# Moving operands of 258 and 260 columns placed at row distances that are multiples of 64 bytes

## The diff under test

The rows of the moving operands get other distances and starting columns. The normalised tokens `xn_hi`, `xn_lo` become views in rows of 320 columns (1280 bytes) in place of 260; the view starts at column 30, so the 258 columns of the own tokens start at column 32, and the halo two columns before. The rows of `z_hi`, `z_lo` that hold the gated rows and the mix become 272 columns (1088 bytes) apart in place of 258. The key weights are kept in two halves, each in a row of 272 columns; before, both halves lay side by side in a row of 520. Three small tiles move into the region that is freed after the first stage, to make room. The number, order, shapes and waits of the matmuls stay.

```diff
+X_AT, X_ROW, Z_ROW, K_ROW = 32, 32 + NC + 30, 272, 272
+assert X_ROW % 32 == 0 and Z_ROW % 16 == 0 and K_ROW % 16 == 0 and X_AT + NC <= X_ROW
...
-        XNH, XNL = sb("xn_hi", [P, KB, NX], F32R), sb("xn_lo", [P, KB, NX], F32R)
+        XNH, XNL = (sb(n, [P, KB, X_ROW], F32R)[:, :, X_AT - HALO:X_AT - HALO + NX] for n in ("xn_hi", "xn_lo"))
...
-        RX, VX, NW = (sb(n, [P, NX]) for n in ("rstd_own", "mean_square_own", "newton"))
...
-        WKH, WKL = sb("wk_hi", [P, KB, KIF], F32R, first), sb("wk_lo", [P, KB, KIF], F32R, first)
+        WKH, WKL = (sb(n, [P, KB, 2, K_ROW], F32R, first)[:, :, :, 0:KH] for n in ("wk_hi", "wk_lo"))
...
+        RX, VX, NW = (sb(n, [P, NX], F32, first) for n in ("rstd_own", "mean_square_own", "newton"))
...
-        over = sb("over_wk_end", [P, 2 * KB * KIF - 4 * KB * NC])
-        ZH, ZL = sb("z_hi", [P, 2 * KB * NC], F32R), sb("z_lo", [P, 2 * KB * NC], F32R)
+        over = sb("over_wk_end", [P, 2 * KB * 2 * K_ROW - 4 * KB * NC])
+        ZH, ZL = sb("z_hi", [P, 2 * KB * Z_ROW], F32R), sb("z_lo", [P, 2 * KB * Z_ROW], F32R)
...
-        CVH, CVL = (z[:, 0:KB * NC].rearrange("p (k n) -> p k n", k=KB) for z in (ZH, ZL))
-        HGH, HGL = (z[:, KB * NC:].rearrange("p (k n) -> p k n", k=KB) for z in (ZH, ZL))
+        CVH, CVL = (z[:, 0:KB * Z_ROW].rearrange("p (k n) -> p k n", k=KB)[:, :, 0:NC] for z in (ZH, ZL))
+        HGH, HGL = (z[:, KB * Z_ROW:].rearrange("p (k n) -> p k n", k=KB)[:, :, 0:NC] for z in (ZH, ZL))
...
-                    nc.scalar.activation(WKH[:, k, :], WKR[:, k, :], ACT.Copy, scale=small("norm", k)).then_inc(wk_hi, 1)
+                    nc.scalar.activation(WKH[:, k], WKR[:, k, :].rearrange("p (a n) -> p a n", a=2), ACT.Copy, scale=small("norm", k)).then_inc(wk_hi, 1)
...
-                    nc.vector.scalar_tensor_tensor(out=WKL[:, k, :], in0=WKR[:, k, :], scalar=small("norm", k), in1=WKH[:, k, :].bitcast(F32),
+                    nc.vector.scalar_tensor_tensor(out=WKL[:, k], in0=WKR[:, k, :].rearrange("p (a n) -> p a n", a=2), scalar=small("norm", k), in1=WKH[:, k].bitcast(F32),
...
-                    halves = (BK[BANKS[j][0][0]][:, 0:KH], 0, KH), (BK[BANKS[j][1][0]][:, 0:KH], KH, KIF)
-                    for dst, c0, c1 in halves:
+                    for half in range(2):
+                        dst = BK[BANKS[j][half][0]][:, 0:KH]
                         for m, (x, w) in enumerate(((WH, WKH), (WH, WKL), (WL, WKH))):
-                            last = nc.tensor.matmul(dst, x[:, s, k, :], w[:, k, c0:c1], start=(k == 0 and m == 0), stop=(k == KB - 1 and m == 2))
+                            last = nc.tensor.matmul(dst, x[:, s, k, :], w[:, k, half], start=(k == 0 and m == 0), stop=(k == KB - 1 and m == 2))
```

## What the kernel has to compute

```python
xn = rmsnorm(x, norm_w)
proj = xn @ w_in                       # 1024 x 10248, split in 13 parts
q, k, v, i_pre, f_pre, o_pre, z_m, b_g, c_g, x_c, z_c, g_m, g_c = split(proj)
h, C1, n1, m1 = mlstm_chunkwise(q, k * DQK ** -0.5, v, i_pre + b_i, log_sigmoid(f_pre + b_f), C0, n0, m0)
h = rms(h) * head_norm_w * sigmoid(o_pre) * silu(z_m)
y_m = h @ w_proj_m
cv, conv1 = short_conv(c_g * x_c, conv0, conv_w)     # width 3
y_c = (silu(z_c) * b_g * cv) @ w_proj_c
mix = sigmoid(g_m) * y_m + sigmoid(g_c) * y_c
out = rmsnorm(x + mix @ w_out, final_norm_w)
```

## The kernel as it stood

| | before |
|---|---|
| time, median of 3 runs | 515.1 us (514.94 to 515.31) |
| the profiled execution's own time | 517.17 us |
| span of its slowest core | 515.6 us (cores: 512.1 to 515.6) |
| TensorE matmul busy | 504.6 us, 98%, 3831 matmuls |
| VectorE, ScalarE, GpSimd busy | 58%, 46%, 9% |
| granted TensorE clock | 0.992 of 2.4 GHz on that core |
| chain that ended last | PE 95%, DMA 2%, DVE 1% |

### One profiled run, no edit

How to read it: one execution, slowest core, us unless ns; L and a number is a source line. 1 busy time by engine, 2 the same in 40 slices (tenths; PEclk the granted TensorE clock), 3 DMA queues, 4 the chain that set the end, 5 groups by cost and what they waited for, 6 DMA issues and landing times.

```text
span 515.6 us, 10543 instructions; the slowest of 8 cores (512.1 to 515.6 us)
## 1 busy us (share of the span) xinstructions
PE 504.6 (98%) x3831; PEld 486.8 (94%) x3831; DVE 299.9 (58%) x496; ACT 234.8 (46%) x378; POOL 48.9 (9%) x45
## 2 busy tenths in 40 slices
PE   8899999999999999999999999999999999999994
PEld 8899999999998888889999999999999999999994
DVE  3555543355789774351347666876678455658642
ACT  4456575344552323253443555445554446334451
POOL 1160000200045132000000000000000000000031
PEclk9899999999999999999999999999999999999998
DMA  7898664343854243223237554554466555564542
GB/s 194 284 269 290 225 222 163 107 167 97 265 169 139 84 134 112 81 85 118 85 93 243 156 164 139 189 165 130 158 183 214 155 187 171 191 253 164 166 124 83
DMA packets 24694, 85.28 MB, mean 165 GB/s; under 512 B 3388, under 2 KB 4036, under 8 KB 24388
## 3 DMA queue, kind: packets, MB, share of 16 engines
q1 hardware_dynamic: 22196, 76.22, 46.8%
q10 hardware_dynamic: 2304, 7.87, 4.8%
q0 software_dynamic: 144, 0.52, 0.3%
HBM read 82.47 MB, written 2.13 MB: 164 GB/s over the span
## 4 chain that ended last, share of the span: by engine, by line
PE 95%; DMA 2%; DVE 1%; SPq 1%; issue 0%; ACT 0%; POOL 0%; DVEq 0%; ACTq 0%; POOLq 0%
PE bank L978 58%; PE bank L966 15%; PE bank L943 14%; PE bank L990 2%; DMA k_prefix<-first_parts 2%; PE bank L1074 1%; PE bank L1075 1%; PE bank L1073 1%; PE bank L1015 0%; PE bank L1055 0%; PE bank L1079 0%; PE bank L1119 0%; SPq L290 0%; PE bank L1090 0%; SPq L289 0%
## 5 line engine op out<-in xcount | busy, mean ns | idle before, releaser
L588 DVE TENSOR_TENSOR operand_lo<-operand_raw,operand_hi 128x1024 fp32r<-128x1024 f32 x115 | 142.6, 1241 | 110.1 <-ACT operand_hi L393 105.5
L978 PE MATMUL bank<-xn_hi,operand_hi 128*128 128x258 f32 (+1 forms) x640 | 184.0, 287 | 0.0
L978 PE MATMUL bank<-xn_hi,operand_lo 128*128 128x258 f32 (+1 forms) x640 | 181.1, 283 | 0.0
L978 PE MATMUL bank<-xn_lo,operand_hi 128*128 128x258 f32 (+1 forms) x640 | 180.3, 282 | 0.0
L393 ACT ACTIVATE operand_hi<-operand_raw 128x1024 fp32r<-128x1024 f32 x115 | 121.0, 1053 | 42.4 <-PE bank L978 25.4
L978 PEld LDWEIGHTS bank<-xn_hi,operand_hi 128*128 128x128 f32 x640 | 120.6, 188 | 0.7 <-issue 0.2
L978 PEld LDWEIGHTS bank<-xn_lo,operand_hi 128*128 128x128 f32 x640 | 120.7, 189 | 0.3
L978 PEld LDWEIGHTS bank<-xn_hi,operand_lo 128*128 128x128 f32 x640 | 120.4, 188 | 0.0
L943 PE MATMUL bank<-wk_hi,operand_hi 128*128 128x260 f32 x224 | 64.5, 288 | 2.7 <-DVE operand_lo L890 2.7
L943 PE MATMUL bank<-wk_hi,operand_lo 128*128 128x260 f32 x224 | 64.1, 286 | 0.0
L943 PE MATMUL bank<-wk_lo,operand_hi 128*128 128x260 f32 x224 | 64.0, 286 | 0.0
(11 more groups left out here) (248 smaller groups left out, 576.1 us busy)
## 6 DMA issues: line engine op xcount, KB each, us to landing
operand_raw<-blocks SPq DMA_DIRECT2D x104, 512.0 KB, 3.8
token_rows<-tiles_r ACTq DMA_DIRECT2D x14, 512.0 KB, 5.3
operand_raw<-tiles_r SPq DMA_DIRECT2D x14, 512.0 KB, 3.4
operand_raw<-tiles_t SPq DMA_DIRECT2D x11, 512.0 KB, 6.6
q_and_k<-x_own SPq DMA_DIRECT2D x2, 1040.0 KB, 11.6
k_prefix<-first_parts SPq DMA_DIRECT2D x4, 260.0 KB, 5.7
k_prefix<-first_parts SPq DMA_DIRECT2D x2, 520.0 KB, 11.1
operand_raw<-first_parts SPq DMA_DIRECT2D x4, 192.0 KB, 6.4
```

The lines of the kernel that those rows point to most:

```text
L588: ins = nc.vector.tensor_tensor(WL[:, j % NHL], operand(j), high, ALU.subtract)
L978: last = nc.tensor.matmul(row_of(b, n), w[:, s, k, :], x[:, k, c0:c0 + n], start=(k == 0 and m == 0), stop=(k == KB - 1 and m == 2))
```

## Measured

Change in run time: +1.3%.

The kernel takes 522.2 us after the change (median) against 515.2 us before: slower by 1.32%, ratio 1.0132 with a 95% interval of 1.0118 to 1.0146. The prediction was 515.3 us, in a range of 512.0 to 517.3.

A forecast was written before the change was run, and what follows sets the result against it. The prediction took TensorE to bound the kernel wherever the change acts. With 3168 x 0 ns from alignment and the other moves hidden by products, it forecast 515.3 us, 8 times in 10 between 512.0 and 517.3.

The forecast's parts named there:

- nothing from the place of a row: All 3168 key and product matmuls reading rows that move: new alignment was claimed to change their time by 0 ns each.
- 3168 x 0 ns: The alignment term: 672 key matmuls and 2496 products read the rows that move, each expected to gain nothing.
- the 10 ns that were looked for: Key matmuls before: if starts off 64 bytes cost, one group of three in four should be about 10 ns shorter.
- the rival that the prediction held this against: Matmuls on moving rows: some 3 ns of each could be a penalty for row starts; faster by over 0.2%, chance 0.24.
- The slower rival: 384 channel and convolution-input matmuls of 260 columns: one more 64-byte block, 4.3 ns each, 1.7 us, 516.8 us; chance 0.28.
- Three small tensors placed elsewhere: Among the other moves: work of ScalarE and VectorE that the products hide; no separate size given.
- The faster rival: All other matmuls on moving rows: a start off 64 bytes costs 3 ns, about 9 us less, 506 us; chance 0.24.
- The 4.3 to 4.7 ns between folds of 256 columns and the others: Folds take 115.4 ns, keys 119.7, products 120.1; extra columns' share is 0.9 to 1.8 ns, some 3 ns possibly alignment.
- TensorE bounds the kernel: Wherever the change acts, waits run matmul to matmul: 432 key matmuls 51.69 us, 672 gated products and mixes 80.68 us.
- copying the key weights in two runs: Wider key-weight copies in two runs: ScalarE and VectorE work that the products hide; no separate size given.

## Afterwards

### Why the prediction was wrong

**The main cause.** The kernel became slower because the new place of the token rows raises the mean price of the matmuls that stream them. With the token rows alone changed, the kernel took 520.4 us against 515.4 us, 5.1 of the 7 us. Of 1920 matmuls with such rows, 1536 of 258 columns went from 119.7 to 121.9 ns and 384 of 260 columns from 119.7 to 126.2 ns, 3.3 and 2.5 us. The rest is a side effect: the tiles behind moved by 32 bytes, and 336 matmuls of 512 columns went from 229.3 to 234.0 ns, 1.6 us. A pad of 32 bytes in the old kernel did the same to them (77.05 to 78.64 us), and made it 2.2 us slower in all. Clock and waits don't explain it: the granted clock of the slowest core was 0.992 before and 0.994 after, and no wait on that core grew. Before, five of the eight cores waited 0.7 to 0.9 us for VectorE's weighed keys ahead of the 512-column matmuls; after, none did, as TensorE came there later.

**The step that failed: nothing from the place of a row.** The prediction put 3168 x 0 ns on it. It took key matmuls of the kernel before, whose rows begin 0, 16, 32 and 48 bytes past a multiple of 64 in turn, saw groups of three at even steps of 0.36 us, and concluded that the place of a row costs nothing. The steps look even only because they are rounded to 0.01 us, as large as the 10 ns that were looked for. In the nanoseconds that the trace keeps, those four groups take 360, 356, 364 and 360 ns, and over the last nine key jobs of all cores the groups average 355 to 364 ns, by their position in the job. Products of 258 columns show it in print; these are the first matmuls of three successive groups in the kernel before (start us, us, instruction):

```profile
247.78 0.28 PE L978 MATMUL bank<-xn_hi,operand_hi 128*128 128x258 f32 x1
...
248.15 0.28 PE L978 MATMUL bank<-xn_hi,operand_hi 128*128 128x258 f32 x1
...
248.50 0.28 PE L978 MATMUL bank<-xn_hi,operand_hi 128*128 128x258 f32 x1
```

One group takes 0.37 us, the next 0.35. A start on 64 bytes isn't what sets this: key groups that start there average 356.9 ns, the others 358.7 to 360.7, about 1 ns of a matmul and not 3. So the rival that the prediction held this against was rightly doubted, but the step from there to "the place costs nothing" had no ground. Keys take 119.7 ns on average before and 119.8 with all their starts on 64 bytes, but they are rows that change place from one to the next. Rows 1280 bytes apart all lie at the same place of 128 bytes, and then the place shows: the same rows 64 bytes later took 121.5 in place of 126.2 ns (260 columns), and four bytes separated 118.9 from 122.0 ns (258 columns). A mean over places that vary says nothing on a place that is fixed.

**The slower rival had a part of the matmuls and the wrong rule.** It said that 384 matmuls of 260 columns reach over one more 64-byte boundary and priced that at 4.3 ns, 1.7 us. They lost 6.5 ns, 2.5 us. The boundary of 64 bytes is refuted as the reason: shifted by 64 bytes, the rows cross as many such boundaries and took 121.5 ns, not 126.2. The rival also left out the 1536 matmuls of 258 columns, the larger part of the loss, since these cross no more boundaries than before.

**"Three small tensors placed elsewhere" was dismissed as work that products hide.** What mattered was not the work on them but the room they left: 3840 - 3168 = 672 bytes is no multiple of 64. The moving rows of 512 columns, which the prediction didn't count among those that move, fell off a 64-byte start. The key halves and gated rows ended up 32 bytes off one as well, at no cost that shows (120.0 and 119.6 ns).

**The faster rival had no ground.** It gave 3 ns to a start on 64 bytes. With all key halves, gated rows and weighed keys on 64 bytes, keys and gated rows took 119.8 ns each, as before (119.7 and 120.1), and the kernel 519.9 us. The 4.3 to 4.7 ns between folds of 256 columns and the others are not a penalty for starts off 64 bytes: there the others kept their price, and the folds rose to it (2.88 us for 24, 120.0 ns).

**What held.** TensorE bounds the kernel, so nearly every nanosecond of a matmul reached the end: the groups sum to 7.3 us and the time grew by 7. No cost of copying the key weights in two runs shows: the steps of it that stand in the chain take 0.74, 0.58 and 0.63 us, before and after.

**What stays open.** How TensorE's reads make a price of a place isn't settled. A count of 128-byte stretches orders the placements, but rows of 258 columns in nine such stretches took from 118.9 to 121.9 ns. The prices are means: even at one fixed place, consecutive matmuls of the same shape don't all cost the same, so the place alone doesn't set the price of one matmul.

### What to carry to other kernels

Where TensorE streams many short fp32r rows back to back, work out for each moving operand where its rows begin and end modulo 128 bytes, and measure before padding them: equal rows at one fixed place may be slower than rows that drift. A row distance that is a multiple of 128 bytes fixes the place for all rows, so a bad one is paid by all. Of the placements tried, only that with own tokens at 120 and halo at 112 bytes was about as cheap as rows that drift (0.5 us less over its 1920 matmuls, by the mean prices), and no kernel tried was faster than the one before. Read small differences from many matmuls, not from a few starts printed to 0.01 us. After adding or removing a tile, add up how far the later tiles move; a pad of 32 bytes alone made the kernel before 2.2 us slower and the kernel after 2 us faster.

### What the runs showed of the hardware that was not expected

- A move of the moving rows by 4 bytes changed the price of a 258-column matmul by 3.1 ns (118.9 to 122.0), a move by 64 bytes that of a 260-column matmul by 4.7 ns (126.2 to 121.5), with shape, number and clock unchanged.
- Matmuls of 512 columns took 226.9 ns with rows on 0 modulo 128 bytes, 229.1 ns on 64 and 233.5 ns on 96.
- The price isn't a matter of the moving rows alone. In the folds the moving operand is a weight block, which lies at the same place in the kernel after and in the one with 32 bytes of padding more; only the stationary tile moved, and 24 of them took 2.88 in place of 2.80 us. The jobs between these folds, for which neither operand had moved, took 5.76 in place of 5.85 us; later jobs of the same shape took 5.86 us in both. What ran just before seems to matter too; that was not tried by itself.
- Matmuls of one shape at one place needn't cost the same. With the token rows eight columns earlier, the matmuls of 258 columns in a job take 121 and 119 ns in turn, though all their rows start at 96 modulo 128. After the change, the first three matmuls of a job of 260 columns take 373 ns, the next three 378 and the later threes 380.
- The Trainium skill, page "TensorE: Matmul & The Clock Gate", section "Wait — 56ns, not 53.3ns?", puts consecutive matmuls at full clock N / 2.4 GHz + about 2.5 ns apart. The traces here, with a granted clock of 1.00 in the stretches compared, don't agree for fp32r rows: 512 columns took 226.9 to 233.5 ns, where that sum gives 215.8, and 258 columns 118.9 to 122.0 ns, where it gives 110.
